# Decoder layer stack on eight cores: gate order, the last softmax weights turned by DMA, and the layer-norm weight load moved

**Trace summary.** How to read it: one execution, slowest core, us unless ns; L and a number is a source line. 1 busy time by engine, 2 the same in 40 slices (tenths; PEclk the granted TensorE clock), 3 DMA queues, 4 the chain that set the end, 5 groups by cost and what they waited for, 6 DMA issues and landing times.

```text
span 1392.3 us, 22299 instructions; the slowest of 8 cores (1387.1 to 1392.3 us)
## 1 busy us (share of the span) xinstructions
PE 1363.3 (98%) x8035; PEld 717.4 (52%) x8035; DVE 657.7 (47%) x1069; ACT 343.3 (25%) x860; POOL 309.0 (22%) x318
## 2 busy tenths in 40 slices
PE   7999999999999999999999999999999999999996
PEld 3565555555444444555444446746555555554443
DVE  0222222223655568898834767672232323246564
ACT  0211111111101167777621223222111111100000
POOL 3010001000211146666732323311000010001111
PEclk9999999999999999999999999999999999999998
DMA  9487643511599654344596234843745354213221
GB/s 141 84 123 116 98 65 49 96 33 39 138 214 207 146 96 81 82 88 97 109 174 154 93 97 116 172 109 69 128 89 111 90 109 91 68 73 123 106 106 76
DMA packets 133124, 148.20 MB, mean 106 GB/s; under 512 B 83896, under 2 KB 100472, under 8 KB 132344
## 3 DMA queue, kind: packets, MB, share of 16 engines
q0 software_dynamic: 17888, 54.05, 24.3%
q1 hardware_dynamic: 110456, 75.82, 22.9%
q10 hardware_dynamic: 4672, 16.91, 3.2%
HBM read 151.02 MB, written 33.16 MB: 132 GB/s over the span
## 4 chain that ended last, share of the span: by engine, by line
PE 90%; DMA 2%; DVE 2%; SPq 2%; POOL 1%; issue 1%; ACT 1%; DVEq 0%; POOLq 0%; ACTq 0%
PE ps L902 43%; PE ps L937 21%; PE ps L1038 4%; PE ps L1181 4%; PE ps L957 2%; PE ps L1129 2%; PE ps L1133 2%; PE ps L1052 2%; PE ps L1046 2%; SPq L489 1%; PE ps L1148 1%; PE ps L1153 1%; DMA xm<-res 1%; DMA hT<-xT 1%; PE ps L875 1%
## 5 line engine op out<-in xcount | busy, mean ns | idle before, releaser
L902 PE MATMUL ps<-hT,wup 128*128 128x512 bf16 (+2 forms) x3280 | 573.4, 338 | 0.0
L902 PEld LDWEIGHTS ps<-hT,wup 128*128 128x128 bf16 x3280 | 320.7, 98 | 251.9 <-issue 0.6
L1521 DVE TENSOR_TENSOR actT<-sg,ps 128x512 bf16<-128x512 f32 (+2 forms) x220 | 128.4, 585 | 462.4 <-ACT sg L1303 462.4
L937 PE MATMUL ps<-wdn,actT 128*128 128x512 bf16 x1364 | 295.1, 379 | 0.0
L1303 ACT ACTIVATE sg<-ps 128x512 f32<-128x512 f32 (+2 forms) x220 | 113.3, 516 | 509.1 <-PE ps L902 477.7
L937 PEld LDWEIGHTS ps<-wdn,actT 128*128 128x128 bf16 x1364 | 133.3, 98 | 160.5 <-issue 0.4
L676 POOL TENSOR_TENSOR mvt<-mvt,cst 128x1 f32<-128x1 f32 x51 | 59.8, 1173 | 512.4 <-DVE mvt L1551 506.3
L1540 DVE SCALAR_TENSOR_TENSOR xr<-ps,xr 128x1024 f32<-128x1024 f32 x31 | 38.0, 1225 | 105.1 <-PE ps L937 105.0
L792 POOL TENSOR_TENSOR mT<-ma,tb 128x512 bf16<-128x512 f32 (+2 forms) x40 | 54.0, 1352 | 74.7 <-DVE tb L1693 74.7
L1129 PE MATMUL ps<-hT,gw 128*128 128x512 bf16 (+2 forms) x312 | 60.5, 337 | 0.3 <-issue 0.2
L1133 PE MATMUL ps<-hT,gw 128*128 128x512 bf16 (+2 forms) x312 | 60.5, 337 | 0.0
(11 more groups left out here) (203 smaller groups left out, 1318.6 us busy)
## 6 DMA issues: line engine op xcount, KB each, us to landing
wup<-f2u POOLq DMA_DIRECT2D x22, 512.0 KB, 7.1
wup<-f1u POOLq DMA_DIRECT2D x19, 512.0 KB, 8.5
xr<-xp SPq DMA_DIRECT2D x16, 512.0 KB, 4.4
res<-xr ACTq DMA_DIRECT2D x16, 512.0 KB, 4.1
xm<-res SPq DMA_DIRECT2D x16, 512.0 KB, 3.5
res<-xm ACTq DMA_DIRECT2D x16, 512.0 KB, 2.8
xr<-res SPq DMA_DIRECT2D x16, 512.0 KB, 3.4
yp<-xr SPq DMA_DIRECT2D x15, 512.0 KB, 2.6
```

What stands on the lines that cost most here:

```text
L902: ins = e.matmul(ps[:, b + half, 0:n], lhsT=w_up(f, j, kc, half), rhs=hT[g][:, kc, :], start=(kc == 0), stop=(kc == 7))
L937: ins = e.matmul(ps[0:n, bank + dh, :], lhsT=actT[g][:, j, lc:lc + n], rhs=wdn[:, j, dh * 512:(dh + 1) * 512], start=(j == 0), stop=(j == ...
L1521: e.tensor_tensor(out=actT[g][:, j, :], in0=sg[u % 3][:, 0:n], in1=ps[:, 2 * pair_of(f, u) + 1, 0:n], op=ALU.mult).then_inc(sem("d_act"), 1)
```

**Starting point.**

| | value |
|---|---|
| median of 3 runs | 1394.56 us (1394.13 to 1395.67) |
| the profiled execution's own time | 1393.88 us |
| span of its slowest core (core 5) | 1392.3 us |
| spans of the eight cores | 1387.1 to 1392.3 us |
| granted TensorE clock, mean of each core | 0.994 to 0.996 |
| PE busy | 1363.3 us (98%) |
| DVE busy | 657.7 us (47%) |
| ACT busy | 343.3 us (25%) |
| POOL busy | 309.0 us (22%) |
| PE share of the chain that ended last | 90% |

**Reference program.**

```python
def swiglu(x, w_up, w_down):
    gate, up = jnp.split(x @ w_up, 2, axis=-1)
    return (jax.nn.silu(gate) * up) @ w_down

def merge_branches(o_attn, o_ret, gr, ga, gb, w_attn_out, w_ret_out, w_o):
    B, L, _ = o_attn.shape
    r = head_group_norm(o_ret).reshape(B, L, RET_V).astype(gr.dtype) * jax.nn.silu(gr)
    merged = jax.nn.sigmoid(ga) * (o_attn @ w_attn_out) + jax.nn.sigmoid(gb) * (r @ w_ret_out)
    return merged @ w_o
...
    for l in range(DEPTH):
        hp = layer_norm(ALPHA * hp + 0.5 * swiglu(hp, ffn1_w_up[l], ffn1_w_down[l]), ln1_g[l], ln1_b[l])
...
        mp, kp, vp, sp = prompt_mixers(hp, w_in[l], attn_sinks[l], rel_bias, w_attn_out[l], w_ret_out[l], w_o[l],
                                       state_ret.dtype)
...
        hp = layer_norm(ALPHA * hp + mp, ln2_g[l], ln2_b[l])
...
        hp = layer_norm(ALPHA * hp + 0.5 * swiglu(hp, ffn2_w_up[l], ffn2_w_down[l]), ln3_g[l], ln3_b[l])
```

**Change tried.** Four things. (1) The gates are no longer taken group by group at the start: gates (group 0, tiles 0 and 1) are followed by (group 1, tiles 0 and 1), then by tiles 2 to 7 of group 0 and of group 1. The wide products of the second gate are put around the retention and attention steps of chunk 14, those of the third around the narrow products of the second and the retention steps of chunk 15. The `wo` tiles are placed by a table: the first stands behind gate 11 (numbered from 0), where it stood behind gate 9. (2) The softmax weights of chunk 15 are transposed on the SyncE queue, as those of the other chunks, ahead of the transposition of `rr` of chunk 14; the eight TensorE transposes are gone. (3) The stores of the last k, v and state and the load of the second layer-norm's weights (`sp_load_ln`) move ahead of the last transposition of `rr`. (4) GpSimd and VectorE take their steps for chunk 15 one to two gates later. The six gate weight tiles are still asked for together when the last v projection has run; that code is unchanged.

```diff
--- before.py
+++ after.py
@@ -177,6 +177,16 @@
         CT_SLOT[_s].append((_g, _c))
 CT_LIST = CT_PRO + [x for s in range(16) for x in CT_SLOT[s]]
 QOFF = {0: (0, 0), 1: (1, 0), 2: (0, 0), 3: (1, 0), 4: (1, 256)}
+
+
+VORD = ([(0, 0), (0, 1), (1, 0), (1, 1)] + [(0, dt) for dt in range(2, 8)] + [(1, dt) for dt in range(2, 8)]
+        + [(g, dt) for g in (2, 3, 4) for dt in range(8)])
+WO_AFTER = {11: 1, 13: 1, 14: 1, 15: 1, 17: 1, 19: 1, 21: 1, 23: 1, 25: 1, 27: 1, 29: 1, 31: 1, 35: 1, 39: 1}
+
+
+def group_made(g):
+
+    return max(v for v in range(len(VORD)) if VORD[v][0] == g) + 1
 
 
 def ct_before(s, half):
@@ -492,9 +502,6 @@
         def sp_norms(e, stage):
             if stage == 1:
 
-                e.wait_ge(sem("p_ro"), 16)
-                e.wait_ge(sem("d_S"), 16)
-                sp_load_ln(e, 1)
                 for k in range(3):
                     e.wait_ge(sem("st_h%d" % k), 16 * x_uses(1, k))
                 e.wait_ge(sem("g_r"), 16)
@@ -576,8 +583,16 @@
         def sp_mixer(e):
             e.dma_start(out=mg[:], in_=mg_d.rearrange("p (a b) -> p a b", b=128)).then_inc(sem("ld_mg"), 16)
             for s in range(18):
-                if 1 <= s <= 15:
+                if 1 <= s <= 16:
                     sp_turn_P(e, s - 1)
+                if s == 17:
+                    e.wait_ge(sem("a_kvo"), 1)
+                    e.dma_start(out=vwp, in_=kvo[:, 0:128]).then_inc(sem("st_kvo"), 16)
+                    e.dma_start(out=kwp, in_=kvo[:, 128:256]).then_inc(sem("st_kvo"), 16)
+                    e.wait_ge(sem("d_S"), 16)
+                    e.dma_start(out=sp_out.rearrange("h k v -> k h v"), in_=Sfin[:]).then_inc(sem("st_sp"), 16)
+                    e.wait_ge(sem("p_ro"), 16)
+                    sp_load_ln(e, 1)
                 if s >= 2:
                     sp_turn_r(e, s - 2)
                 if s < 16:
@@ -604,11 +619,6 @@
                     e.wait_ge(sem("g_srot"), 1)
                     for h in range(4):
                         e.dma_start(out=kscr[h], in_=qk32[h * 32:h * 32 + NS, 1, :]).then_inc(sem("st_vscr"), 16)
-            e.wait_ge(sem("a_kvo"), 1)
-            e.dma_start(out=vwp, in_=kvo[:, 0:128]).then_inc(sem("st_kvo"), 16)
-            e.dma_start(out=kwp, in_=kvo[:, 128:256]).then_inc(sem("st_kvo"), 16)
-            e.wait_ge(sem("d_S"), 16)
-            e.dma_start(out=sp_out.rearrange("h k v -> k h v"), in_=Sfin[:]).then_inc(sem("st_sp"), 16)
 
         def sp_store_state(e, b):
             e.wait_ge(sem("d_sn"), b + 1)
@@ -785,11 +795,12 @@
                     pool_Sg(e, s - 1)
 
         def pool_m(e, v):
-            g, n = v // 8, GROUPS[v // 8][1]
+            g, dt = VORD[v]
+            n = GROUPS[g][1]
             e.wait_ge(sem("d_mb"), v + 1)
-            if g >= 2 and v % 8 == 0:
+            if g >= 2 and dt == 0:
                 e.wait_ge(sem("p_wo"), TILES_OF[g - 2][-1] + 1)
-            e.tensor_tensor(out=mT[g % 2][:, v % 8, 0:n], in0=ma[v % 2][:, 0:n], in1=tb[v % 2][:, 0:n], op=ALU.add).then_inc(sem("g_m"), 1)
+            e.tensor_tensor(out=mT[g % 2][:, dt, 0:n], in0=ma[v % 2][:, 0:n], in1=tb[v % 2][:, 0:n], op=ALU.add).then_inc(sem("g_m"), 1)
 
         def pool_gates(e):
 
@@ -801,10 +812,10 @@
             for what, i in order_gates():
                 if what == "gate":
                     pool_m(e, i)
-                    if i == 1:
+                    if i == 2:
                         pool_pow(e, 15)
+                    if i == 3:
                         pool_rr(e, 15)
-                    if i == 1:
                         e.wait_ge(sem("p_PV"), 16)
                         e.wait_ge(sem("d_sgr"), 16)
                         e.dma_start(out=wo[:].rearrange("p a b -> p (a b)"), in_=wo_d).then_inc(sem("ld_wo"), 16)
@@ -826,15 +837,13 @@
 
 
         def order_gates():
-            o = [("gate", v) for v in range(8)]
-            tiles = list(range(NT))
+            o = []
             done = 0
-            for g, every in ((1, 2), (2, 2), (3, 2), (4, 4)):
-                for i in range(8):
-                    o.append(("gate", g * 8 + i))
-                    if i % every == every - 1:
-                        o.append(("wo", done))
-                        done += 1
+            for v in range(len(VORD)):
+                o.append(("gate", v))
+                for _ in range(WO_AFTER.get(v, 0)):
+                    o.append(("wo", done))
+                    done += 1
             u = 0
             while done < NT:
                 o.append(("wo", done))
@@ -1011,13 +1020,6 @@
                     ins = e.matmul(ps[:, 7, h * 128:(h + 1) * 128], lhsT=qkT[:, h, :], rhs=Sb[k % 2][:, h, :], start=False, stop=True)
             ins.then_inc(sem("p_ro"), 1)
 
-        def pe_PT(e):
-            e.wait_ge(sem("d_P"), 16)
-            e.wait_ge(sem("a_tb"), 1)
-            for i in range(8):
-                ins = e.transpose(out=psT16[5][:, i * 128:(i + 1) * 128], in_=Pb[:, i, :], identity=identb[:])
-            ins.then_inc(sem("p_PT"), 1)
-
         def pe_PV(e, k):
             e.wait_ge(sem("d_PT"), k + 1)
             e.wait_ge(sem("d_S"), k + 1)
@@ -1110,32 +1112,32 @@
                 ins = e.matmul(ps[:, 5, :], lhsT=gw[0][:, 8 * (s - 14) + kc, :], rhs=hT[0][:, kc, :], start=(kc == 0), stop=(kc == 7))
             ins.then_inc(sem("p_ga" if s == 14 else "p_gb"), 1)
 
-        def pe_gate(e, v):
-            pe_gate_wide(e, v)
-            pe_gate_narrow(e, v)
-
-        def pe_gate_wide(e, v):
-            g, dt = v // 8, v % 8
-            c0, n = GROUPS[g]
+        def pe_gate_a(e, v):
+            g, dt = VORD[v]
+            n = GROUPS[g][1]
             if g == 0:
                 e.wait_ge(sem("ld_gw%d" % dt), 16)
+            if v == 1:
+                e.wait_ge(sem("d_rot"), 16)
+            e.wait_ge(sem("a_ta"), v)
+            for kc in range(8):
+                ins = e.matmul(ps[:, 0, 0:n], lhsT=gw[dt][:, kc, :], rhs=hT[g][:, kc, :], start=(kc == 0), stop=(kc == 7))
+            ins.then_inc(sem("p_ga"), 1)
+
+        def pe_gate_b(e, v):
+            g, dt = VORD[v]
+            n = GROUPS[g][1]
+            e.wait_ge(sem("a_tb"), v)
+            for kc in range(8):
+                ins = e.matmul(ps[:, 1, 0:n], lhsT=gw[dt][:, 8 + kc, :], rhs=hT[g][:, kc, :], start=(kc == 0), stop=(kc == 7))
+            ins.then_inc(sem("p_gb"), 1)
+
+        def pe_gate_narrow(e, v):
+            g, dt = VORD[v]
+            c0, n = GROUPS[g]
             if v == 0:
-                e.wait_ge(sem("d_rot"), 16)
                 e.wait_ge(sem("a_vrb"), 16)
                 e.wait_ge(sem("d_sgr"), 16)
-            if v:
-                e.wait_ge(sem("a_ta"), v)
-                for kc in range(8):
-                    ins = e.matmul(ps[:, 0, 0:n], lhsT=gw[dt][:, kc, :], rhs=hT[g][:, kc, :], start=(kc == 0), stop=(kc == 7))
-                ins.then_inc(sem("p_ga"), 1)
-                e.wait_ge(sem("a_tb"), v)
-                for kc in range(8):
-                    ins = e.matmul(ps[:, 1, 0:n], lhsT=gw[dt][:, 8 + kc, :], rhs=hT[g][:, kc, :], start=(kc == 0), stop=(kc == 7))
-                ins.then_inc(sem("p_gb"), 1)
-
-        def pe_gate_narrow(e, v):
-            g, dt = v // 8, v % 8
-            c0, n = GROUPS[g]
             if dt == 0:
                 e.wait_ge(sem("a_oa"), min(TILES_OF[g][-1] + 1, 16))
                 wait_turned(e, "t_r", min(TILES_OF[g][-1] + 1, 16))
@@ -1169,7 +1171,7 @@
                 e.wait_ge(sem("a_oa"), 16)
             else:
                 e.wait_ge(sem("d_res"), NT + v + 1)
-            e.wait_ge(sem("g_m"), 8 * g + 8)
+            e.wait_ge(sem("g_m"), group_made(g))
             if t == 16:
                 for kc in range(8):
                     for c in range(4):
@@ -1263,19 +1265,25 @@
             for s in range(16):
                 pe_slot(e, s)
             pe_proj_v(e, 15)
+            pe_gate_a(e, 1)
             pe_ro(e, 14)
             pe_PV(e, 14)
+            pe_gate_b(e, 1)
             for what, i in order_gates():
                 if what == "gate":
-                    pe_gate_wide(e, i)
+                    if i >= 3:
+                        pe_gate_a(e, i)
+                        pe_gate_b(e, i)
+                    pe_gate_narrow(e, i)
+                    if i == 0:
+                        pe_gate_a(e, 2)
                     if i == 1:
-                        pe_PT(e)
                         pe_rs(e, 15)
                         pe_U(e, 15)
+                        pe_gate_b(e, 2)
                     if i == 2:
                         pe_ro(e, 15)
                         pe_PV(e, 15)
-                    pe_gate_narrow(e, i)
                     if i == 7:
                         pe_sampled_rT(e)
                     if i == 16:
@@ -1382,12 +1390,15 @@
             e.wait_ge(sem("p_ga" if s == 14 else "p_gb"), 1)
```

(28 more changed lines are left out.)

**After the run.** New time over old: 1.0155, so slower.

| | before | after |
|---|---|---|
| median | 1395.02 us (4 runs, 1394.13 to 1395.67) | 1416.97 us (4 runs, 1416.89 to 1417.53) |
| ratio to before, 95% interval | 1 | 1.0155 [1.0139, 1.0172] |
| spans of the eight cores | 1387.1 to 1392.3 us | 1410.9 to 1416.0 us |
| mean granted TensorE clock | 0.994 to 0.996 | 0.986 to 0.989 |
| PE busy on the slowest core | 1363.3 us (98%) | 1365.2 us (96%) |

The change made the kernel 22 us slower.

The account below looks back on a forecast made before the run. TensorE, busy nearly without a break, was taken as the bound. A loss of about 21 us waiting for the transposition, plus 1 to 2 us of lower clock, less 2.63 + 1.7 us, gave about +17: 1412; predicted 1411 us, range 1389 to 1418.

Parts of the forecast that it names:

- The transposition lands with the end of the backlog: Chunk 15's DMA transposition, issued among six gate weight loads, lands when they do; quiet 3.5 us, half-size among loads 23.2 us.
- The moment of landing: Chunk 15's turned weights expected at about 717 to 719 us, the third gate's narrow products at about 720 to 721.
- TensorE cannot pass the third gate's narrow products: At the third gate, TensorE waits for VectorE's second-gate work, which stands behind the turned weights; loss about 21 us.
- The lower clock behind the hole: After TensorE's idle time at the third gate, a lower clock costs another 1 to 2 us.
- The later hole closes and gives 2.63 + 1.7 us back: Wait behind a late residual tile (2.63 us) and slower matmuls after it (1.7 us) vanish, as wo starts two gates later.
- The gains that the reordering was worth: Holes at the gates, the lower clock behind one, and eight TensorE transposes (about 0.5 us): some 5 to 7 us could go.

**Why the kernel became slower, and where the forecast was right or off.**

**The main cause.** In the changed kernel the softmax weights of the last chunk, 256 KB, are transposed by a DMA that is issued in the midst of six gate weight loads, 2 us after the first of them on core 5. It lands with the last of them, 30.8 us after its issue; the median of all 16 such transpositions, read on core 1, is 3.1 us. VectorE waits 26.90 us for it, and TensorE, the engine that sets the time, waits 25.33 us behind VectorE and then runs its next two products in 3.22 us instead of 1.73. The kernel went from 1395.0 to 1417.0 us (ratio 1.0155 [1.0139, 1.0172]). Three runs show that this is the cause, and that the rest of the change together costs nothing. With the transposes of that chunk back on TensorE and all else as changed, the kernel took 1389.5 us, 0.33% faster than before. With the DMA transposition alone put into the old kernel it was slower by the ratio 1.0169 [1.0152, 1.0186]. With the DMA transposition kept but the six loads asked for only when it had landed, it landed in 3.0 us and the kernel took 1387.9 us, 0.45% faster than before.

**"The transposition lands with the end of the backlog": right.** The forecast rested on a transposition of half the size that took 23.2 us among the same loads, while one of this size took 3.5 us on quiet engines. With none, three and six loads around it the transposition took 3.0, 17.4 and 30.8 us (and the kernel 1387.9, 1402.8 and 1417.0 us), so its delay grows with what is in flight, some 14 us for three loads of 768 KB. The Trainium skill, page "DMA: Bandwidth & Descriptors", section "Issuing engines are not separate DMA queues", says that DMAs begun from ScalarE, SyncE or GpSimd run on the same 16 DMA engines and interleave whoever started them. The trace agrees as far as the sharing goes: the loads come from GpSimd and the transposition from SyncE, the DMA share of the idle stretch was 1.04 on core 1, and the transposition took nearly 28 us longer than on quiet engines. How the engines take turns between the two queues, packet by packet, no run here shows.

**The moment of landing: 2 to 3 us too early.** The forecast put it at 717 to 719 us and TensorE's restart at 720 to 721; on core 5 these were 720.7 and 722.9. It read the end of the backlog from a row of two loads whose figure, 28.8 us, is the median of both. The last load alone, read by a narrower window (689.6 to 689.8 us) of the same trace of the kernel before, took 31.7 us, to about 721:

```profile
gw<-wg POOLq DMA_DIRECT2D x1, 768.0 KB, 31.7
```

So the transposition of half the size, which had landed at 717.8 us, came some 3 us ahead of the last load and did not mark the end of the backlog, as the forecast read it.

**"TensorE cannot pass the third gate's narrow products": right.** They started at 722.91 us instead of 700.33 on core 5, 22.6 us later, where 20 to 21 were forecast, and chunk 15's 0.8 us of attention and retention, done by then before the change, still stood behind them. Of the 22.6 us, 1.4 are a later start of the whole stage in that execution (the last eight matmuls of the v projections start at 683.74 us instead of 682.38). VectorE works its program in order and has the masks of the last chunk ahead of the second gate's product.

**The lower clock behind the hole: right on core 5, more on others.** The granted clock was 0.57 over the 22 idle us of core 1 and 0.50, the lower level of 1.2 GHz, in the 4 us after. On core 5 it cost 1.5 us on the two narrow products, where 1 to 2 us were forecast. On core 1, the slowest, the work from the restart to the second wide product of the fourth gate took 7.15 us (724.78 to 731.93), where the kernel with the loads held back took 4.56 for the same (697.29 to 701.85 on its core 4): 2.6 us. Over the eight cores this cost was 1.5 to 2.8 us.

**"The later hole closes and gives 2.63 + 1.7 us back": true on one core, and mis-sized in the sum.** That hole, TensorE waiting behind a residual tile at 750 us, was read on core 5. Before the change no other core of the eight had an idle row of TensorE there, although VectorE waited for the tile on the others too (5.56 us on core 0, 4.73 on core 3). The time of the kernel is that of its slowest core, and after the change this was core 1, which had no such hole to close. From the last eight matmuls of the v projections to the end of the last gate, core 5 went from 223.95 to 243.27 us, 19.3 us more; the other seven cores took 20.4 to 24.6 us more, 22.6 on average. Behind the gates every core took 486 us in both kernels. (The whole spans say the same less cleanly: core 1 went from 1389.3 to 1416.0 us, but 3.25 of these 26.7 us had passed before those matmuls, and from one execution to the next a core's span moves by several us.) So deducting 4.3 us from the whole kernel's time is the step that failed: with it the sum gave +17 where +22 was measured, and without it the sum gives about +22. That this meets the measurement so closely is in part luck: the landing and the lower clock cost more than forecast, and a gain that the forecast had not counted, told below, stood against them. The range, 1389 to 1418 us, held the result near its upper end.

**The gains that the reordering was worth: there, and small.** The forecast put 5 to 7 us at most in the holes of the gate stage, the later one included, and in the eight TensorE transposes. With the transposes on TensorE the reordered kernel gains 4.6 us, with the DMA transposition and held loads 6.2 us (1394.06 against 1389.47 and 1387.85). In the first of these TensorE had no idle row above 0.8 us on its slowest core between 680 and 800 us. The second also had two small GpSimd steps ahead of the six loads, which take GpSimd 3.29 us to issue; the two things were not separated. Part of the gain is time that the lower clock had cost before the change on other cores than core 5, the one read for the forecast. Before the change cores 0, 1, 2, 4 and 6 had a granted clock of 0.76 from 693 to 700 us, at and behind the 2 to 3 us hole at the head of the gates, and cores 3, 5 and 7 had 1.00; with the transposes on TensorE in the new order all eight had 1.00 there. On core 4 of the kernel before, the second gate's narrow products and the wide one behind them took 5.14 us (693.52 to 698.66), on core 5 3.79 us (693.71 to 697.50). The stretch of core 4 (columns: length, busy us of PE, PEld, DVE, ACT, POOL, granted clock, DMA share, GB/s):

```profile
693.00:700.00 7.00, 6.95 (x30) 3.01 (x32) 3.22 (x6) 2.00 (x5) 3.76 (x3) 0.76 1.02 162
```

**What to carry to other kernels.**

Before a step moves from a compute engine to DMA, look at what is in flight at that moment: its price is not its quiet latency but the time until the loads asked for ahead of it, and just behind, have landed. Where the loads have slack, hold them until the short transfer is through; here each three loads held back took some 14 us off the kernel, and TensorE on the slowest core never waited for one of them. And when a forecast subtracts a hole, look for the same hole, and for a low clock, on the other cores first: closing one core's hole is worth no more than the time by which that core is slower than the next.

**What the runs showed of the hardware that was not expected.**

On core 1 of the changed kernel the transposition and the next two transfers on its queue finished within 0.7 us of each other, as the backlog ended. The transposition of 256 KB issued at 691.63 us, one of half its size issued at 697.56, and the first small store issued at 711.11 landed 30.9, 25.5 and 12.1 us later: at 722.5, 723.1 and 723.2 us.

The issue itself stretched under that load. On the same core the instruction that issues the next transposition held the SyncE queue for 13.45 us, where the one before the loads took 1.18:

```profile
684.24 1.18 SPq L566 DMA_TRANSPOSE rT<-rr  x1
...
697.56 13.45 SPq L566 DMA_TRANSPOSE rT<-rr  x1
```
